# Sparse attention: three groups of index products stand one head later among the query products

## The chip, the cores and the metric

The kernel runs on one core of a Trainium2 chip. The metric is the device time of one execution in microseconds, the median of several runs. Everything is float32; matrix products of the feed-forward stages are split into a rounded part and a rest (float32r), those of the stage that is changed are plain float32.

## The reference, cut to what matters

The model is a small hybrid network on 512 tokens and 16 meta tokens (528 in all, `TOK`): a differential-attention layer, a sparse-attention layer, a layer of state-space scan, dilated attention and cross attention, with feed-forward blocks between. The change lies in the sparse attention. An index score of every query and key is made from 8 small heads, the 128 best keys of each query are kept, and 16 heads attend to these alone:

```python
act = jax.nn.relu(jnp.einsum("bqhd,bsd->bqhs", qi, k_idx) * IDX_DIM ** -0.5)
score = jnp.einsum("bqh,bqhs->bqs", wi, act).astype(jnp.float32)
score = jnp.where(cid[None, :] <= cid_q[:, None], score, NEG_INF)
_, sel = lax.top_k(score, k_sel)
kv = gather(c_kv, sel)
...
logits = (jnp.einsum("bqhr,bqkr->bqhk", qa, kv).astype(jnp.float32) * B_KV_RANK ** -0.5
          + jnp.swapaxes(bias, -1, -2))
p = jax.nn.softmax(jnp.where(valid[:, :, None, :], logits, NEG_INF), axis=-1)
```

The absorbed queries `qa` are `c_q @ w_uq`, 256 numbers for each of 16 heads, normed. The kernel doesn't gather: it adds a mask of minus 1e30 to the logits of the keys that were not chosen.

## The kernel before, in words

The stage is `dsa_stage`; its second half, `latent_heads` (line 1521 on), is the block that is changed. Each engine has its own program, written out by hand, and they wait for each other by semaphores. There is no scheduler: the order of the Python loops is the order on each engine.

Three kinds of work stand interleaved on TensorE in the loop over the 16 heads:

- **Query products** (`query(hd)`, L1604): four products of 128x512 with the weights of one head, which SyncE loads into one of three slots (L1577) as soon as the query three heads before is done. ScalarE takes them (`take_query`): a square (L1721) and two scaled copies (L1723). GpSimd adds the two halves of the square (L1591), and TensorE sums that over partitions (`sums`, L1611), one head later.
- **Index products** (`index_scores(n)`, L1620), 40 of them, called products 0 to 39 here. The 512 queries are four tiles of 128 with 144, 272, 400 and 528 visible keys. Tiles 0, 1 and 2 have 8 products each (0 to 7, 8 to 15, 16 to 23), one for each index head; tile 3 has 16 (24 to 39), since its 528 keys are two pieces of 264. Product n goes to one of three PSUM banks, so it waits for relu n-3.
- **Value products** (`values(n)`, L1629), ten of them, after the loop.

ScalarE applies the relu to each index product (`relu(n)`, L1713), in the same places between its queries as TensorE. The relus have four slots, so relu n waits for accumulation n-4. VectorE accumulates (L1789 the first of a piece, L1792 the others), product by product, in order of n. After the last product of a tile it selects the tile's 128 best keys: 16 rounds of finding eight maxima (L1800) and striking them out (L1802), then one operation that turns what is left into a mask (L1804). It reaches the first accumulation of the next tile only after that. After the fourth selection it computes `mean_u` (L1810); ScalarE takes its root (L1767), and behind that root on ScalarE stand all value products but the first two (L1734). The values have two PSUM banks, so a value product waits for ScalarE to have taken the one two before. The loop of the heads' softmax begins with the first transposition (L1654), after the last value.

Where the index products stand among the heads is one table, `INDEX_AT`: for a head, the range of products that TensorE issues ahead of that head's query, and that ScalarE takes ahead of taking it. Both engines read it:

```python
for hd in range(B_HEADS):
    for n in range(*INDEX_AT.get(hd, (0, 0))):
        index_scores(n)      # relu(n) in ScalarE's program
    query(hd)                # take_query(hd) there
    if hd:
        sums(hd - 1)         # TensorE alone
```

VectorE's program doesn't read the table.

Of the kernel before, what the change touches and what calls it, by code (L numbers as in the profile page):

```python
# [92 lines left out]
def build(nc, x_t, meta_t, mem_t, bias_onehot, dil_onehot, rel_bias, dil_table, gains, wi, wo, w_out,  # L93
# [3 lines left out]
    with top:  # L97
# [1230 lines left out]
        def dsa_stage():  # L1328
            with ExitStack() as st:
                mix = sb(st, "b_mix", [P, KC, SEQ])  # L1330
                bw = sb(st, "b_bw", [P, HEADS, TOK])
                ckv = sb(st, "b_ckv", [P, 2, TOK])
                vals = sb(st, "b_vals", [P, QT, B_HEADS * 64])
                valm = sb(st, "b_valm", [META, B_HEADS * 64])
                mb = sb(st, "b_mb", [P, QT, TOK])
                g_lat = sb(st, "b_g_lat", [P, 3, 2])
                early = sb(st, "b_work", [P, EARLY])
                widx = sb(st, "b_widx", [P, QT, IDX_HEADS])
                eps_q = sb(st, "b_eps_q", [P, QT])
                uv = mix[:, 0:4, :].rearrange("p k t -> p (k t)").rearrange("p (h n) -> p h n", h=B_HEADS)  # L1340
                c_bw, uq0, uq1, uq2, uv_there = sems(st, "b_")
                uq_there = [uq0, uq1, uq2]
                with ExitStack() as s2:
                    latents(s2, ckv, g_lat, widx, eps_q, uv, bw, c_bw, early, uq_there, uv_there)
                with ExitStack() as s2:
                    latent_heads(s2, ckv, vals, valm, g_lat, widx, eps_q, mb, mix, uv, bw, c_bw, early, uq_there, uv_there)
# [174 lines left out]
        def latent_heads(st, ckv, vals, valm, g_lat, widx, eps_q, mb, mix, uv, bw, c_bw, early, uq_there, uv_there):  # L1521
# [25 lines left out]
            jobs, of_tile = [], []  # L1547
            for i in range(QT):
# [3 lines left out]
                jobs += [(i, hd, a, b) for hd in range(IDX_HEADS) for a, b in cuts]  # L1552
            of_tile.append(len(jobs))
            AHEAD = 4
            INDEX_AT = {0: (0, of_tile[1]), 2: (of_tile[1], of_tile[1] + AHEAD), 3: (of_tile[1] + AHEAD, of_tile[2]),
                        5: (of_tile[2], of_tile[2] + AHEAD), 7: (of_tile[2] + AHEAD, of_tile[3]),
                        10: (of_tile[3], of_tile[3] + AHEAD), 11: (of_tile[3] + AHEAD, of_tile[3] + 9),
                        12: (of_tile[3] + 9, len(jobs))}
            VALUES_FIRST = 2
            I_BANK = (4, 5, 6)  # L1560
            V_BANK = (5, 6)
# [10 lines left out]
            with nc.Block() as block:  # L1572
# [23 lines left out]
                def _(pe):  # L1596
# [18 lines left out]
                    def index_scores(n):  # L1615
                        i, hd, a, b = jobs[n]
                        hs = slice(64 * (hd % 2), 64 * (hd % 2) + 64)
                        if n >= 3:
                            pe.wait_ge(relued, 1 + n - 2)
                        pe.matmul(acc[:, I_BANK[n % 3], 0:b - a], qidx[hs, hd // 2, i * P:(i + 1) * P],  # L1620
                                  kidx[hs, a:b], start=True, stop=True).then_inc(i_mm, 1)
# [48 lines left out]
                    for hd in range(B_HEADS):  # L1670
                        for n in range(*INDEX_AT.get(hd, (0, 0))):
                            index_scores(n)
# [34 lines left out]
                def _(act):  # L1707
                    def relu(n):
                        _, _, a, b = jobs[n]
                        act.wait_ge(i_mm, 1 + n + 1)  # L1710
                        if n >= 4:
                            act.wait_ge(i_added, 1 + n - 3)
                        act.activation(act_r[:, n % 4, 0:b - a], acc[:, I_BANK[n % 3], 0:b - a], ACT.Relu,  # L1713
                                       scale=64 ** -0.5).then_inc(relued, 1)
# [45 lines left out]
                    for hd in range(B_HEADS):  # L1760
                        for n in range(*INDEX_AT.get(hd, (0, 0))):
                            relu(n)
# [1547 lines left out]
```

## Time and profile before

| | |
|---|---|
| median of 3 runs | 3623.39 us (3623.25 to 3624.80) |
| the profiled execution | 3632.25 us |
| its span, first to last instruction | 3630.5 us |
| mean granted TensorE clock | 0.986 of full |
| TensorE busy | 3514.6 us, 97% of the span |
| VectorE busy | 1747.6 us, 48% |
| ScalarE busy | 1331.9 us, 37% |
| GpSimd busy | 594.8 us, 16% |

PE is TensorE, PEld its loads of weights, DVE VectorE, ACT ScalarE, POOL GpSimd, SP SyncE. Times in the trace are microseconds from the start of the span. A busy share is a mean over stages that have different limits, so it doesn't say what a change in one stage is worth; for that the stage itself is read in order of time. A timeline row merges instructions that follow each other without a gap; a bracket at its end gives the idle time of the engine just before it, and what ended that. TensorE's instructions of one float32 product show as two records, so a query of four products is a row of x8. The ends of matmuls are modelled, and a row can overlap the next by a few hundredths.

### The profile page before, as it was taken

The numbers are of one execution on the slowest core, as the hardware profiler recorded it, in microseconds if no ns is written. First come the engines' busy times: TensorE is split into PE (matmuls) and PEld (weight loads), VectorE is DVE, ScalarE is ACT, GpSimd is POOL, SyncE is SP. The second block draws the span as 40 slices with busy tenths as digits, with TensorE's granted clock in tenths as the row PEclk, the third lists the DMA queues.
The fourth block names the chain that finished last, engine by engine and source line by source line (L and its number), as shares of the span: only waits on it lengthen the run. The fifth ranks groups of instructions, "written<-read, shape, count | busy, mean of one in ns | idle before, by whom it ended". The sixth has DMA issues, their size and how long they took to land. (4 is left out here: it accounts for less than half of the span.)

```text
span 3630.5 us, 51394 instructions
## 1 busy us (share of the span) xinstructions
PE 3514.6 (97%) x20338; PEld 2953.8 (81%) x20338; DVE 1747.6 (48%) x2511; ACT 1331.9 (37%) x1845; POOL 594.8 (16%) x656
## 2 busy tenths in 40 slices
PE   8999999999999999999999999999989999899998
PEld 7999977799999999854547888888866777678886
DVE  5443377554434443267635443544369643544433
ACT  4332366443323332134524432343231243334421
POOL 0000122200000000011005755530032323320000
PEclk9999999899999999999999999999999999999999
DMA  4322411022222222300013233332234521322222
GB/s 167 141 85 88 137 53 53 21 102 92 82 87 99 92 82 87 133 30 27 1 38 114 98 109 124 126 110 88 86 133 140 151 59 53 134 99 104 96 91 79
DMA packets 124082, 334.91 MB, mean 92 GB/s; under 512 B 15192, under 2 KB 58456, under 8 KB 107957
## 3 DMA queue, kind: packets, MB, share of 16 engines
q1 hardware_dynamic: 120884, 324.90, 26.3%
q0 software_dynamic: 3072, 8.39, 0.6%
q8 instruction: 72, 1.18, 0.1%
q14 instruction: 54, 0.43, 0.0%
HBM read 316.36 MB, written 25.40 MB: 94 GB/s over the span
## 5 line engine op out<-in xcount | busy, mean ns | idle before, releaser
L371 PE MATMUL acc<-fb_xh,fb_wh 128*128 128x264 f32 x1408 | 287.7, 285 | 3.2 <-DVE fb_wl L554 3.2
L371 PE MATMUL acc<-fb_xl,fb_wh 128*128 128x264 f32 x1408 | 287.9, 286 | 0.0
L371 PE MATMUL acc<-fb_xh,fb_wl 128*128 128x264 f32 x1408 | 287.5, 286 | 0.0
L371 PE MATMUL acc<-fd_xh,fd_wh 128*128 128x512 f32 x704 | 275.6, 391 | 3.2 <-DVE fd_wl L554 3.2
L371 PE MATMUL acc<-fd_xl,fd_wh 128*128 128x512 f32 x704 | 274.5, 390 | 0.0
L371 PE MATMUL acc<-fd_xh,fd_wl 128*128 128x512 f32 x704 | 274.4, 390 | 0.0
L446 ACT ACTIVATE fb_wh<-fb_raw 128x2048 fp32r<-128x2048 f32 (+1 forms) x74 | 124.7, 1686 | 284.6 <-PE acc L430 172.2
L371 PEld LDWEIGHTS acc<-fb_xh,fb_wh 128*128 128x128 f32 x1408 | 219.9, 189 | 3.6 <-DVE fb_wl L554 3.4
L371 PEld LDWEIGHTS acc<-fb_xl,fb_wh 128*128 128x128 f32 x1408 | 219.1, 189 | 0.0
L371 PEld LDWEIGHTS acc<-fb_xh,fb_wl 128*128 128x128 f32 x1408 | 218.7, 189 | 0.0
L549 DVE TENSOR_TENSOR fb_wl<-fb_raw,fb_wh 128x2048 fp32r<-128x2048 f32 (+1 forms) x74 | 148.3, 2004 | 142.1 <-ACT fb_wh L446 141.1
L549 DVE TENSOR_TENSOR fd_wl<-fd_raw,fd_wh 128x2048 fp32r<-128x2048 f32 (+1 forms) x74 | 152.6, 2062 | 130.7 <-ACT fd_wh L446 129.6
L446 ACT ACTIVATE fd_wh<-fd_raw 128x2048 fp32r<-128x2048 f32 (+1 forms) x74 | 124.8, 1686 | 247.1 <-PE acc L430 156.6
L446 ACT ACT_TABLE_LOAD x60 | 77.0, 1283 | 298.5 <-PE acc L371 298.4
L1591 POOL TENSOR_TENSOR b_work<-b_work 128x512 f32<-128x512 f32 x16 | 20.7, 1292 | 945.0 <-ACT b_work L1721 945.0
L788 POOL TENSOR_TENSOR fa_wl<-fa_raw,fa_wh 128x1024 fp32r<-128x1024 f32 x30 | 71.1, 2375 | 635.2 <-ACT fa_wh L1030 635.2
L371 PEld LDWEIGHTS acc<-fd_xh,fd_wh 128*128 128x128 f32 x704 | 132.5, 188 | 31.9 <-DVE fd_wl L554 4.0
L371 PEld LDWEIGHTS acc<-fd_xl,fd_wh 128*128 128x128 f32 x704 | 132.6, 188 | 27.9 <-issue 0.5
L371 PEld LDWEIGHTS acc<-fd_xh,fd_wl 128*128 128x128 f32 x704 | 132.5, 188 | 27.9
L371 PE MATMUL acc<-fa_xh,fa_wh 128*128 128x264 f32 x704 | 144.6, 287 | 7.3 <-DVE fa_wl L554 7.3
L646 DVE SCALAR_TENSOR_TENSOR h<-acc,h 128x264 f32<-128x264 f32 (+1 forms) x72 | 35.1, 516 | 231.3 <-PE acc L430 231.3
L371 PE MATMUL acc<-fa_xl,fa_wh 128*128 128x264 f32 x704 | 144.7, 287 | 0.0
(556 smaller groups left out, 9131.9 us busy)
## 6 DMA issues: line engine op xcount, KB each, us to landing
fb_raw<-wi_dram SPq DMA_DIRECT2D x42, 1024.0 KB, 4.8
fd_raw<-wi_dram SPq DMA_DIRECT2D x42, 1024.0 KB, 4.7
fb_raw<-wo_dram SPq DMA_DIRECT2D x32, 704.0 KB, 4.1
fd_raw<-wo_dram SPq DMA_DIRECT2D x32, 704.0 KB, 4.0
fa_raw<-wi_dram SPq DMA_DIRECT2D x20, 1024.0 KB, 4.8
ff_raw<-wi_dram SPq DMA_DIRECT2D x20, 1024.0 KB, 4.8
fa_raw<-a_qkv_dram SPq DMA_DIRECT2D x24, 512.0 KB, 4.3
m_raw<-gate_w_dram SPq DMA_DIRECT2D x24, 512.0 KB, 3.5
```

The source lines that it names most:

```text
L371: last = pe.matmul(acc[:, up_base(p, b) + 2 * a + q, 0:w], x[:, k, a, :], part[:, k, t0:t0 + w], start=k == 0 and part is xh and x is wv, ...
L446: act.activation(wh[:, b, 0:n_], raw[:, b, 0:n_], ACT.Copy).then_inc(rounded, 1)
L549: dve.tensor_tensor(wl[:, b, 0:n_], raw[:, b, 0:n_], wh[:, b, 0:n_].bitcast(F32), ALU.subtract).then_inc(split, 1)
L646: last = dve.scalar_tensor_tensor(hv, acc[:, down_base(p) + 2 * (c % 2) + q, 0:w], 0.5, hv, ALU.mult, ALU.add)
L788: pool.tensor_tensor(wl[:, c % RING, :], raw[:, c % RING, :], wh[:, c % RING, :].bitcast(F32), ALU.subtract).then_inc(split, 1)
L1591: pool.tensor_tensor(sq_sum[:, hd % 2, :], sq[:, hd % 2, 0, :], sq[:, hd % 2, 1, :], ALU.add).then_inc(added_sq, 1)
```

## The change

Three entries of the table get another key. Products 12 to 15 (the second half of tile 1) stand ahead of the query of head 4 instead of head 3, products 28 to 32 (tile 3) ahead of head 12 instead of 11, and products 33 to 39 ahead of head 13 instead of 12.

```diff
-            INDEX_AT = {0: (0, of_tile[1]), 2: (of_tile[1], of_tile[1] + AHEAD), 3: (of_tile[1] + AHEAD, of_tile[2]),
+            INDEX_AT = {0: (0, of_tile[1]), 2: (of_tile[1], of_tile[1] + AHEAD), 4: (of_tile[1] + AHEAD, of_tile[2]),
                         5: (of_tile[2], of_tile[2] + AHEAD), 7: (of_tile[2] + AHEAD, of_tile[3]),
-                        10: (of_tile[3], of_tile[3] + AHEAD), 11: (of_tile[3] + AHEAD, of_tile[3] + 9),
-                        12: (of_tile[3] + 9, len(jobs))}
+                        10: (of_tile[3], of_tile[3] + AHEAD), 12: (of_tile[3] + AHEAD, of_tile[3] + 9),
+                        13: (of_tile[3] + 9, len(jobs))}
```

On TensorE, around the queries of heads 2 to 4, the difference of the two orders. L1604 is a query, L1611 the sums of the head before, L1620 a group of index products:

```order
 L1604 MATMUL acc<-b_work 128x512 x4
 L1611 MATMUL acc<-ones,b_work 128x1 x4
-L1620 MATMUL acc<-b_work 128x272 x4
 L1604 MATMUL acc<-b_work 128x512 x4
 L1611 MATMUL acc<-ones,b_work 128x1 x4
+L1620 MATMUL acc<-b_work 128x272 x4
 L1604 MATMUL acc<-b_work 128x512 x4
 L1611 MATMUL acc<-ones,b_work 128x1 x4
```

Products 12 to 15 went behind query 3 and the sums of head 2; queries 2 and 3 now follow each other, and query 4 comes behind the group as query 3 did.

On ScalarE at the same place, where L1721 and L1723 take a query and L1713 are the relus:

```order
 L1721 ACTIVATE b_work<-acc 128x1024
 L1723 ACTIVATE l_q_all<-acc,b_g_lat 128x512 x2
+L1721 ACTIVATE b_work<-acc 128x1024
+L1723 ACTIVATE l_q_all<-acc,b_g_lat 128x512 x2
 L1713 ACTIVATE b_work<-acc 128x272 x4
 L1721 ACTIVATE b_work<-acc 128x1024
 L1723 ACTIVATE l_q_all<-acc,b_g_lat 128x512 x2
-L1721 ACTIVATE b_work<-acc 128x1024
-L1723 ACTIVATE l_q_all<-acc,b_g_lat 128x512 x2
 L1713 ACTIVATE b_work<-acc 128x400 x4
```

The four relus 12 to 15 stand behind the taking of query 3, not ahead of it; the relus of products 16 to 19 (400 columns) are where they were.

On TensorE, around the queries of heads 10 to 14:

```order
 L1604 MATMUL acc<-b_work 128x512 x4
 L1611 MATMUL acc<-ones,b_work 128x1 x4
+L1604 MATMUL acc<-b_work 128x512 x4
+L1611 MATMUL acc<-ones,b_work 128x1 x4
 L1620 MATMUL acc<-b_work 128x264 x5
 L1604 MATMUL acc<-b_work 128x512 x4
 L1611 MATMUL acc<-ones,b_work 128x1 x4
 L1620 MATMUL acc<-b_work 128x264 x7
-L1604 MATMUL acc<-b_work 128x512 x4
-L1611 MATMUL acc<-ones,b_work 128x1 x4
 L1604 MATMUL acc<-b_work 128x512 x4
 L1611 MATMUL acc<-ones,b_work 128x1 x4
```

Query 11 now stands ahead of products 28 to 32, query 12 between them and products 33 to 39, and three queries (13, 14, 15) follow the last index product instead of four. VectorE's, GpSimd's and SyncE's orders are the same in both kernels.

## Rows read from the trace of the kernel before

**Rows 1.** Windows: us, each engine's busy us and instructions, clock, DMA share, GB/s.

```profile
1580.00:1693.00 113.00, 102.48 (x364) 55.08 (x364) 91.71 (x243) 49.59 (x90) 20.68 (x16) 0.94 0.13 40
...
1706.00:1860.00 154.00, 151.74 (x684) 86.81 (x684) 94.76 (x308) 83.75 (x268) 0.00 (x0) 1.00 0.00 1
```

**Rows 2.** Waits from 1570 to 1700 us: total us, times, longest.

```profile
PE acc L1620 <- ACT b_work L1713: 10.4, 7, 5.9
...
ACT l_rq L1767 <- DVE l_mean_u L1810: 7.9, 1, 7.9
...
DVE b_mb L1792 <- ACT b_work L1713: 6.4, 1, 6.4
```

**Rows 3.** Timeline of TensorE's weight loads: start, us, instructions, [idle before, releaser].

```profile
1694.46 0.30 PEld L1629 LDWEIGHTS acc<-b_mix,b_ckv 128*128 128x128 f32 x2 [0.71 <-ACT b_vals L1734]
```

**Rows 4.** Timeline of TensorE, heads 0 to 3.

```profile
1579.35 2.44 PE L1620 MATMUL acc<-b_work 64*128 64x144 f32 x16 [0.93 <-PEq L1373]
1581.72 7.13 PE L1604 MATMUL acc<-b_work 128*128 128x512 f32 x16
...
1596.47 1.18 PE L1620 MATMUL acc<-b_work 64*128 64x272 f32 x6
1599.46 0.72 PE L1620 MATMUL acc<-b_work 64*128 64x272 f32 x2 [1.80 <-ACT b_work L1713]
1600.11 5.40 PE L1604 MATMUL acc<-b_work 128*128 128x512 f32 x8
```

**Rows 5.** Windows of TensorE alone: us, busy us and instructions, granted clock.

```profile
1600.60:1604.00 3.40, 3.40 (x5) 0.50 0.00 0
...
1651.90:1658.60 6.70, 6.69 (x10) 0.50 0.00 0
```

**Rows 6.** Timeline of TensorE, heads 7 to 13.

```profile
1622.10 1.61 PE L1620 MATMUL acc<-b_work 64*128 64x400 f32 x6
1624.05 0.94 PE L1620 MATMUL acc<-b_work 64*128 64x400 f32 x2 [0.34 <-ACT b_work L1713]
...
1644.88 1.15 PE L1620 MATMUL acc<-b_work 64*128 64x264 f32 x6
1651.91 1.70 PE L1620 MATMUL acc<-b_work 64*128 64x264 f32 x4 [5.88 <-ACT b_work L1713]
1653.54 6.22 PE L1604 MATMUL acc<-b_work 128*128 128x512 f32 x8
...
1664.13 3.70 PE L1604 MATMUL acc<-b_work 128*128 128x512 f32 x8
...
1668.48 3.68 PE L1604 MATMUL acc<-b_work 128*128 128x512 f32 x8
```

**Rows 7.** Timeline of ScalarE, the end of taking query 3.

```profile
1606.46 1.26 ACT L1723 ACTIVATE l_q_all<-acc,b_g_lat 128x512 f32<-128x512 f32 x2
```

**Rows 8.** Groups by line, 1579 to 1706 us: count, busy us, mean ns, idle before.

```profile
L1713 ACT ACTIVATE b_work<-acc 128x264 f32<-128x264 f32 (+3 forms) x40 | 14.3, 401 | 10.3 <-DVE b_mb L1789 6.1 <-PE acc L1620 2.7 <-DVE b_mb L1792 1.1
```

**Rows 9.** Timeline of VectorE: accumulations of tiles 1 to 3, and mean_u.

```profile
1599.00 4.07 DVE L1792 SCALAR_TENSOR_TENSOR b_mb<-b_work,b_widx,b_mb 128x272 f32<-128x272 f32 x7
...
1621.88 0.43 DVE L1789 TENSOR_SCALAR b_mb<-b_work,b_widx 128x400 f32<-128x400 f32 x1
...
1651.01 0.81 DVE L1789 TENSOR_SCALAR b_mb<-b_work,b_widx 128x264 f32<-128x264 f32 x2
1651.91 4.01 DVE L1792 SCALAR_TENSOR_TENSOR b_mb<-b_work,b_widx,b_mb 128x264 f32<-128x264 f32 x7
...
1693.41 0.22 DVE L1810 SCALAR_TENSOR_TENSOR l_mean_u<-acc,b_eps_q 128x64 f32<-128x64 f32 x1
```

**Rows 10.** Timeline of TensorE, the last eight value products.

```profile
1690.89 14.13 PE L1629 MATMUL acc<-b_mix,b_ckv 128*128 128x512 f32 x32
```

**Rows 11.** DMA issues, 1575 to 1700 us: KB each, median us to landing.

```profile
b_work<-b_uq_dram SPq DMA_DIRECT2D x13, 256.0 KB, 2.6
```

**Rows 12.** Timeline of GpSimd: two of the sixteen additions.

```profile
1622.53 1.64 POOL L1591 TENSOR_TENSOR b_work<-b_work 128x512 f32<-128x512 f32 x1 [3.05 <-ACT b_work L1721]
1629.76 1.28 POOL L1591 TENSOR_TENSOR b_work<-b_work 128x512 f32<-128x512 f32 x1 [5.59 <-ACT b_work L1721]
```

## The prediction, made before the changed kernel ran

> **What bounds the kernel now.** I read the page first, for the whole; then the windows, for the stretch that the edit touches; then the waits in it; last the timelines of TensorE, ScalarE, VectorE and GpSimd, because a change of order can only be costed in order of time. The edited block runs from about 1580 to 1706 us. Up to 1693 us TensorE is busy 102.48 of 113 us and VectorE 91.71 [rows 1]. Neither figure says which of them sets the end; the waits do. TensorE waits 10.4 us for ScalarE's relus; VectorE waits once, 6.4 us, for a relu; ScalarE waits once, 7.9 us, for `mean_u` [rows 2]. That last wait names the bound: `mean_u` stands behind VectorE's last selection, and ScalarE takes no value product but the first two before it. So VectorE's chain (40 accumulations and four selections, in order) ends this block, with TensorE close behind: the weight load of the first value product that needs a bank freed by ScalarE comes at 1694.46, and had waited just 0.71 us [rows 3]. From 1706 to 1860 us the heads repeat with TensorE busy 151.74 of 154 us, and no step there waits for a moment in time [rows 1]. A shift of the block's end therefore passes to the end of the kernel one to one.
>
> **Part 1, products 12 to 15, behind query 3.** Today products 12 to 14 are issued at 1596.47, ahead of VectorE: relu 12 needs a slot that accumulation 8 frees, that waits for the selection of tile 0, and TensorE stands still 1.80 us before product 15 [rows 4]. Then the granted clock reads 0.50 of full, 1.2 GHz, from 1600.60 to 1604.00 [rows 5], and query 3 takes 5.40 us [rows 4] where query 12 takes 3.70 at 2.4 GHz [rows 6]. Moved, query 3 starts at 1596.47 and ends at 1600.17; products 12 to 14 follow one query with its sums after its start, 4.35 us as from query 12 to 13 [rows 6], so at 1600.8. But ScalarE now has query 3 ahead of relu 12. It takes 2.21 us: from the query's end (1600.11 + 5.40 = 1605.51 [rows 4]) to 1607.72 [rows 7]. So relu 12 starts at 1602.4 at the latest; the step itself overlaps its neighbour a little, and with 0.40 us of its own, the mean of the forty relus [rows 8], I put its end at 1602.7. VectorE has finished its first four accumulations of tile 1 at 1600.75 (1599.00 plus three of the seven in 4.07 us [rows 9]). **It stands still 1.95 us where it did not stand still at all**, and selection 1 ends 1.95 us later. Product 15 starts at 1602.75 and query 4 0.65 us behind it, as query 3 today (1599.46 to 1600.11 [rows 4]), at 1603.4. Today it starts 0.65 us (4.35 - 3.70) behind query 3's end, at 1606.15; that is 2.75 us sooner. Only the next step could make use of that.
>
> **Part 2, what is late next: product 23, not itself moved.** TensorE reaches products 20 to 22 at 1619.35 instead of 1622.10 and is through 1.61 us later, at 1620.96 [rows 6]. Relu 20 needs accumulation 16, which follows selection 1: 1621.88 plus 0.43 today [rows 9], 1624.3 with the delay. With a relu of 400 columns and the hand-overs, 0.6 us by my estimate from that mean, product 23 starts at 1624.9, against 1624.05 [rows 6]. So the 1.80 us wait comes back as 3.9 us. The clock's price after it appears in no row of this length. The nearest: a first-product wait of 0.93 us that was followed by two queries in 7.13 us, full speed, price 0; the wait of 1.80, price 1.70 [rows 4, 6]; the wait of 5.88, where 6.70 us of work ran at 0.50, price 3.35 [rows 5, 6]. I take 1.70, the price of the nearer of the two that cost something, which makes TensorE 0.85 + 1.70 = 2.55 us late from there; ends 0 and 3.35.
>
> **Part 3, products 28 to 39.** Today products 28 to 30 are through at 1646.03, and TensorE then stands still 5.88 us because relu 28 waits for selection 2; query 11 then runs at the low clock [rows 5, 6], and VectorE waits its 6.4 us for relu 33 behind it [rows 2]. Moved, query 11 takes the place of that wait: it starts at 1644.88 + 2.55 = 1647.4, and products 28 to 30 run from 1651.8 to 1653.0. Selection 2 ends 1.95 us later, accumulation 24 starts at 1652.96 instead of 1651.01 [rows 9], relu 28 is done at 1653.85 (0.45 for the accumulation, 0.4 for the relu) and product 31 starts at 1653.9: a wait of 0.9 us. Query 12 starts at 1654.6 and, since the 0.93 us wait cost no clock, ends at 1658.3; ScalarE's 2.21 us and a relu of 0.4 bring accumulation 33 to 1660.9. VectorE was through with accumulation 32 at 1655.92 [rows 9], now at 1657.87, so it waits 3.05 us instead of 6.4. In sum **VectorE gains 3.3 us here and has lost 1.95**: its chain ends 1.35 us earlier, `mean_u` starts at 1692.05 instead of 1693.41 [rows 9]. If the 0.9 us wait did lower the clock, 1.70 comes on top.
>
> **Part 4, the end of the block.** Three queries stand behind product 39 instead of four. Query 13 starts at about 1662.75, not 1668.48 [rows 6], 5.7 us earlier, so the value products that start at 1690.89 [rows 10] start at 1685.2, and the first two of the eight are through at 1688.6. The next needs a bank that ScalarE empties only after `mean_u`: its weight load comes at 1694.46 - 1.35 = 1693.1. TensorE now stands still 4.5 us where it waited 0.71. Six values of 1.7 us each (eight in 14.13 with the 0.71 in them [rows 3, 10]) are left, at the clock found there. The price lies between the 1.70 behind the wait of 1.80 us and the 3.35 behind that of 5.88; I take the middle, 2.5.
>
> Sum: -1.35 + 2.5 = 1.15, **+1.2 us**. No instruction is added or removed; the orders of VectorE, GpSimd and SyncE stay. SyncE's loads of query weights are each issued when the query three before is done, and land in 2.6 us [rows 11], with two queries of 4.35 us between: I cost them at nothing, and if one did land late it would show as a wait before L1604.
>
> GpSimd meets VectorE: an addition took 1.64 us beside accumulations, 1.28 us otherwise [rows 12]. Moved, the addition of query 11 would run to about 1653.5, over accumulation 24 at 1652.96. I leave that out of the sum and put 0.36 (1.64 - 1.28) in the upper end.
>
> The Trainium skill says of this (SBUF — State Buffer, Who interferes with whom) that VectorE and GpSimd share one pair of ports, held by whoever starts first until its instruction ends, and that the other blocks. The lengthened addition agrees with it. By the rule accumulation 24 would wait the full 0.55 us and the sum would be about +1.7 instead of +1.2.
>
> **Against the runs.** The profiled execution took 3632.25 us, 8.9 above the median of 3623.39 (runs 3623.25 to 3624.80). I take the sum as a difference: 3633.4 for the profiled one, **3624.6 us** for the median. A measurement of this kernel can't tell less than about 0.2%, 7.2 us, from no change.
>
> **The rivals.**
> - *A, the forecast* (0.62): VectorE gains a little, the clock takes it back.
> - *B, the clock doesn't fall in front of the values* (0.18). For: 0.93 us cost nothing. Against: 4.5 us is far above the 1.80 that did. Then -1.35: 3622.0.
> - *C, every wait costs the high price* (0.13). 3.35 after part 2 brings products 28 to 32 about 0.8 us later, a lowered clock after them 1.70, the values 3.35: -1.35 + 0.8 + 1.70 + 3.35 = +4.5, 3627.9.
> - *D, the low clock lasts through all six values* (0.03), the one that is slower beyond doubt. Place: 1693 to 1706 us; each value takes 3.4 instead of 1.7, so 10.2 - 1.35 = +8.9, 3632.3. It decides when over 8.6 us of clock price fall in the values (7.2 + 1.35). For: after the 5.88 us wait the clock stayed low through 6.70 us of work. Against: that work began with small products; here it is dense, and after 1.80 us query 3 had the full clock back at 1604.00.
> - *E, TensorE, not VectorE, ends the block* (0.02). Then the waits of 1.80 and 5.88 and the prices behind them, 1.70 and 3.35, are all won: -12.7, 3610.7. Against: ScalarE's 7.9 us for `mean_u` [rows 2].
> - *F, the edit moves waits and nothing at the end* (0.02): 3623.4. The rows of the order do show it taking hold.
>
> **How the numbers follow.** The range runs from B less the scatter of the runs above their median (1.41), 3620.6, to C, 3627.9, with a little of the addition's 0.36: 3628.0. A, B, C and F lie inside, which is more than 8 in 10; the prices of the clock can't be bounded closer. All four lie within 7.2 us, so: faster by over 0.2% 0.02 (E), within it 0.95, slower 0.03 (D).
>
> **What would show it.** Right: VectorE waits about 2 us before an accumulation of tile 1; the longest wait of TensorE among the queries stands before product 23, 3 to 5 us; the 5.88 us wait is about 1; accumulation 33 starts near 1661; a new TensorE wait of 4 to 5 us in the value products, with a clock of 0.50 behind it; their end within 3 us of 1705.02 (1690.89 + 14.13). Wrong: accumulation 12 starts without a wait (part 1); `mean_u` over 1 us away from 1692.05 (parts 1 to 3); full clock behind the wait in the values (B); the values' end later by more than 5 us (D) or earlier by more than 3 (E).

## The result, and the profile after

The changed kernel took 3635.1 us, the median of 14 runs (3632.17 to 3639.21); the kernel before, 14 runs beside and ahead of it, took 3629.7 (3623.25 to 3632.28). The ratio is **1.0019, with a 95% interval of 1.0012 to 1.0026**: 4 to 9 us, about 7, slower (the two medians alone lie 5.4 us apart). The prediction was 3624.6 in a range of 3620.6 to 3628.0, a rise of 1.2. Part of that distance is no effect of the change: the three runs of before that the prediction went by lay at the bottom of what this kernel does. But 3623.39 times 1.0019 is 3630.3, and that is outside the range too.

The profiled execution of the changed kernel took 3635.97 us, its page says:

```profile
span 3634.3 us, 51394 instructions
...
PE 3517.9 (97%) x20338; PEld 2953.3 (81%) x20338; DVE 1749.2 (48%) x2511; ACT 1331.2 (37%) x1845; POOL 596.8 (16%) x656
```

The span is 3.8 us longer than in the profiled execution before, TensorE's busy time 3.3 us: the same products, more of them at the low clock. The waits of the block (us in total, times, longest), to be laid beside [rows 2]:

```profile
ACT l_rq L1767 <- DVE l_mean_u L1810: 12.2, 1, 12.2
...
DVE b_mb L1792 <- ACT b_work L1713: 9.2, 3, 6.0
...
PE acc L1620 <- ACT b_work L1713: 7.6, 7, 3.9
...
PE acc L1629 <- ACT b_vals L1734: 4.2, 1, 4.2
```

TensorE's waits for the relus fell from 10.4 to 7.6 us, and a new one of 4.2 stands in the values. VectorE waits 9.2 us in three places where it waited 6.4 in one. TensorE in order of time, the places of [rows 4, 6, 10]:

```profile
1624.51 1.70 PE L1620 MATMUL acc<-b_work 64*128 64x400 f32 x2 [3.91 <-ACT b_work L1713]
1626.13 6.50 PE L1604 MATMUL acc<-b_work 128*128 128x512 f32 x8
...
1655.05 1.20 PE L1620 MATMUL acc<-b_work 64*128 64x264 f32 x4 [0.68 <-ACT b_work L1713]
1656.18 5.14 PE L1604 MATMUL acc<-b_work 128*128 128x512 f32 x8
...
1688.12 3.68 PE L1629 MATMUL acc<-b_mix,b_ckv 128*128 128x512 f32 x8
1696.01 12.26 PE L1629 MATMUL acc<-b_mix,b_ckv 128*128 128x512 f32 x24 [4.20 <-ACT b_vals L1734]
1708.96 0.28 PE L1654 MATMUL acc<-ident,b_work 128*16 128x128 f32 x1 [0.69 <-ACT b_vals L1734]
```

The 1.80 us wait and the slow query 3 are gone; 3.91 us stand before product 23 instead, and query 7 takes 6.50. The 5.88 us wait before product 31 has become 0.68, and still query 12 behind it takes 5.14. The last six values take 12.26 us. VectorE, the places of [rows 9]:

```profile
1602.34 2.28 DVE L1792 SCALAR_TENSOR_TENSOR b_mb<-b_work,b_widx,b_mb 128x272 f32<-128x272 f32 x4 [1.91 <-ACT b_work L1713]
...
1655.03 2.83 DVE L1792 SCALAR_TENSOR_TENSOR b_mb<-b_work,b_widx,b_mb 128x264 f32<-128x264 f32 x5 [1.32 <-ACT b_work L1713]
1663.85 4.01 DVE L1792 SCALAR_TENSOR_TENSOR b_mb<-b_work,b_widx,b_mb 128x264 f32<-128x264 f32 x7 [5.98 <-ACT b_work L1713]
...
1694.96 0.23 DVE L1810 SCALAR_TENSOR_TENSOR l_mean_u<-acc,b_eps_q 128x64 f32<-128x64 f32 x1
```

The granted clock of TensorE (us, busy us and instructions, clock) in four stretches, to be laid beside [rows 5]:

```profile
1624.50:1631.80 7.30, 7.29 (x9) 0.50 0.00 0
1655.70:1659.10 3.40, 3.40 (x7) 0.50 0.02 5
1696.70:1700.10 3.40, 3.40 (x6) 0.50 0.00 0
1860.50:1863.90 3.40, 3.40 (x6) 0.50 0.00 0
```

The first three stand behind the three waits. The last was not expected: it lies at the end of the loop over the heads, 150 us behind the edit. TensorE's rows there in the changed kernel:

```profile
1858.10 0.27 PE L1654 MATMUL acc<-ident,b_work 128*16 128x128 f32 x1 [0.75 <-ACT b_mix L1757]
...
1859.64 1.15 PE L1664 MATMUL acc<-b_work,b_valm 16*64 16x512 f32 x2 [0.83 <-ACT b_work L1752]
1860.72 3.93 PE L1666 MATMUL acc<-b_work,b_vals 128*64 128x512 f32 x8
1864.58 3.70 PE L1702 MATMUL acc<-b_mix,b_work 128*128 128x512 f32 x8
```

And in the kernel before:

```profile
1854.86 0.27 PE L1654 MATMUL acc<-ident,b_work 128*16 128x128 f32 x1 [0.75 <-ACT b_mix L1757]
...
1856.39 1.07 PE L1664 MATMUL acc<-b_work,b_valm 16*64 16x512 f32 x2 [0.83 <-ACT b_work L1752]
1857.39 2.37 PE L1666 MATMUL acc<-b_work,b_vals 128*64 128x512 f32 x8
```

The same two waits, 0.75 and 0.83 us, stand in both. Before, the clock stays up behind them and the products of L1666 take 2.37 us; now they take 3.93. From the first transposition to the output product (L1702) it is 153.98 us before and 155.62 now.

### The profile page after: what moved, and what is told of

The parts are those of the page before. It is cut to its first block and busy times, and to the rows that moved or that the text cites. A ratio compares the mean times of both kernels' runs of the same rounds, so it can differ in the third digit from the quotient of the medians.

```text
span 3634.3 us, 51394 instructions
## 1 busy us (share of the span) xinstructions
PE 3517.9 (97%) x20338; PEld 2953.3 (81%) x20338; DVE 1749.2 (48%) x2511; ACT 1331.2 (37%) x1845; POOL 596.8 (16%) x656
```

## The experiments

Theory 1: the loss is the low clock, behind the new waits and at the end of the loop. Theory 2: only VectorE's chain up to `mean_u` counts. All kernels of one group ran on the same chip beside runs of the kernel before; ratios are to those. To compare profiles I measure from the first index product: before, `mean_u` starts at 114.06 us and the first transposition at 126.36; in the changed kernel 115.89 and 129.89. The whole stretch from the first index product to the start of the output product (L1702), called the stage here, takes 280.34 us before and 285.51 in the changed kernel.

**The change again, and its two halves.** Three kernels: the changed one as it is, products 12 to 15 moved alone, products 28 to 39 moved alone. The rows of the table that count, its ranges written out:

```diff
 e0: no difference to the changed kernel
 e1, tile 1 alone
+ ..., 2: (8, 12), 4: (12, 16), 5: (16, 20), 7: (20, 24), 10: (24, 28), 11: (28, 33), 12: (33, 40)
 e2, tile 3 alone
+ ..., 2: (8, 12), 3: (12, 16), 5: (16, 20), 7: (20, 24), 10: (24, 28), 12: (28, 33), 13: (33, 40)
```

> The changed kernel, unaltered, on the chip of the three runs beside it. Theory 1 (the clock): the block from 1580 to 1709 us is longer than before by 1.5 us on VectorE's chain (mean_u) and by 1.7 to 3.4 us of low clock behind the new wait in the values, and where the low stretches fall differs from execution to execution; so 4 to 7 us over before, a ratio of 1.001 to 1.002, and executions that differ among each other by 3 us or more. Theory 2 (only VectorE's chain counts, the clock is hidden): 1 to 2 us over before, 1.0003 to 1.0006. In the profile both expect a wait of about 4 us before product 23 and one of 4 to 5 us in the values.

> Only products 12 to 15 moved (head 3 to 4); 28 to 39 stay as before. VectorE waits 1.9 us before accumulation 12 and the wait of 3.9 us before product 23 comes. Selection 2 ends about 1.9 us later, so the wait before product 31 stays, about 5 us, with the low clock behind it, and accumulation 33 starts 1 to 2 us later than the 1662.28 of before. Theory 1: +1.5 to +4 us over before (VectorE's chain, more when the clock is low behind both waits); the values keep their 0.7 us wait. Theory 2: +1.5 to +2. If the whole loss of the change sat in this part: +5 to +7.

> Only products 28 to 39 moved (heads 11, 12 to 12, 13); 12 to 15 stay at head 3. The 1.80 us wait before product 15 stays; the wait before product 31 falls from 5.9 to about 1.5 us; VectorE's wait before accumulation 33 from 6.4 to 3 to 5 us, so mean_u starts 1.6 to 3.3 us earlier than 1693.41. TensorE stands still 4 to 6 us in the values. Theory 1: the clock behind that wait, 1.7 to 3.4 us, takes it back: between -2 and +2 us against before, ratio 0.9995 to 1.0005. Theory 2: the full 1.6 to 3.3 us are gained, 0.9991 to 0.9996.

Measured: the change again 1.0019 (1.001 to 1.0028), tile 1 alone 1.0007 (0.9998 to 1.0016), tile 3 alone **1.0016** (1.0007 to 1.0025). The change again falls as theory 1 had it. Its profile is a second one of the changed kernel, and its low stretches fall otherwise: query 12 runs at the full clock behind the same wait of 0.68 us, and the products at the end of the loop take 4.53 us.

```profile
1655.70 1.25 PE L1620 MATMUL acc<-b_work 64*128 64x264 f32 x4 [0.68 <-ACT b_work L1713]
1656.89 3.70 PE L1604 MATMUL acc<-b_work 128*128 128x512 f32 x8
...
1860.37 4.53 PE L1666 MATMUL acc<-b_work,b_vals 128*64 128x512 f32 x8
```

Its stage takes 283.50 us. Tile 1 alone has a stage 1 us longer than before, less than the 1.5 to 4 expected; its ratio can't be told from 1. Tile 3 alone is a miss of both theories: this half was to gain. Its TensorE rows:

```profile
1650.40 1.69 PE L1620 MATMUL acc<-b_work 64*128 64x264 f32 x4 [1.96 <-ACT b_work L1713]
1652.03 6.02 PE L1604 MATMUL acc<-b_work 128*128 128x512 f32 x8
...
1692.76 13.00 PE L1629 MATMUL acc<-b_mix,b_ckv 128*128 128x512 f32 x24 [4.22 <-ACT b_vals L1734]
```

The 5.88 us wait shrank to 1.96, but query 12 behind it took 6.02 us, nearly as slow as query 11 before (6.22); `mean_u` starts at 114.26, nothing is gained on VectorE, and the values pay for their new wait. The first transposition comes at 129.01, 2.65 us later than before, and the head loop, with a low stretch at its end, takes 155.65. So a wait made shorter by four microseconds cost nearly the same in this profile. It is one draw: in e7 below, the same up to that place, query 12 took 4.65 us behind the same 1.96.

**ScalarE takes three values ahead of waiting for `mean_u`.** This takes the wait in the values away, in the changed kernel, with the rest of it unaltered:

```diff
+                    for n in range(VALUES_FIRST, VALUES_FIRST + 3):
+                        take_values(n)
                     act.wait_ge(u_mean, 2)
                     act.activation(rq[:, :, :], mean_u[:, :, :], ACT.Sqrt).then_inc(u_root, 1)
-                    for n in range(VALUES_FIRST, len(v_jobs) - 3):
+                    for n in range(VALUES_FIRST + 3, len(v_jobs) - 3):
                         take_values(n)
```

> The changed kernel, with ScalarE taking three value products (the third to fifth) ahead of waiting for mean_u, not behind it. TensorE then has no wait of 4 us in the values and no low clock there; its eight values end at about 1688.1 + 13.8 = 1702, and the first transposition comes at about 1702.6 instead of 1708.96. Theory 1: 5 to 7 us less than the changed kernel, so between 3 us less than before and 1 more, ratio 0.999 to 1.0003. Theory 2, with the end set by mean_u and what follows it on VectorE and ScalarE whatever TensorE does: like the changed kernel within 1.5 us, since mean_u stays at 1694.96.

Measured: 0.9997 (0.9988 to 1.0006). The eight values run in one row:

```profile
1686.01 13.98 PE L1629 MATMUL acc<-b_mix,b_ckv 128*128 128x512 f32 x32
1700.67 0.28 PE L1654 MATMUL acc<-ident,b_work 128*16 128x128 f32 x1 [0.69 <-ACT b_vals L1734]
```

`mean_u` stands at 115.63, as late as in the changed kernel, and yet the first transposition comes at 123.44, 6.45 us earlier than there, and the loop takes 153.98. Theory 2 is out: `mean_u` sets the end only because ScalarE holds the values back behind it.

**The waits filled, not removed.** Products whose result nobody reads keep TensorE computing through a wait; every order and every wait for another engine stays.

```diff
 e4, in values(n), ahead of the wait for ScalarE
+                        if n == 4:
+                            for _ in range(6):
+                                pe.matmul(acc[:, 4, 128:512], ones[:, :], q_all[:, 0, 0:384], start=True, stop=True)
 e6, beside that in index_scores(n), ahead of the wait for the relu
+                        if n == 23:
+                            pe.wait_ge(q_ev, 1 + 1)
+                            for _ in range(5):
+                                pe.matmul(acc[:, 7, 128:512], ones[:, :], q_all[:, 0, 0:384], start=True, stop=True)
```

> The changed kernel with six more products of 128x384 (their result unused) ahead of the value product that waits 4.2 us for ScalarE, so that TensorE computes through most of that wait. The wait for ScalarE and every other order stay. Theory 1 (it is the low clock behind the wait that costs): no stretch at 0.50 in the values, the first transposition 1.7 us or more earlier (128.2 us after the first index product instead of 129.9), and if the low stretch at the end of the head loop, seen in all three profiles that had one in the values and in none that had not, follows from the first, that one goes too and the loop takes 153.98 us instead of 155.6: in sum 2 to 4 us less than the changed kernel, ratio to before 1.0005 to 1.0013. Theory 2 (it is the wait and not the clock): the time of the changed kernel, 1.0019, or more by what the added products take. If the low stretch at the loop's end has nothing to do with the values, it is still there in the profile.

> As the run before, with five more such products ahead of product 23 too, inside its wait of 3.9 us. Query 7 then takes 3.70 us instead of 4.8 to 6.5, VectorE doesn't wait for relu 28, and mean_u starts 1 to 3 us earlier than the 115.9 (113 to 115) us after the first index product. Theory 1: 1 to 3 us less than with the values' wait filled alone, ratio to before 0.9998 to 1.0008. Theory 2: like the changed kernel, 1.0019. In both the waits of 3.9 and 4.2 us are filled, not gone, so no gain beyond before's time by more than 1 us.

Measured: the values' wait filled **1.0000** (0.9991 to 1.0009), both filled 1.0004 (0.9995 to 1.0013). TensorE with the values' wait filled (L1628 are the added products; line numbers have moved by three):

```profile
1688.03 4.03 PE L1628 MATMUL acc<-l_q_all,ones 128*128 128x384 f32 x12
1692.41 10.57 PE L1632 MATMUL acc<-b_mix,b_ckv 128*128 128x512 f32 x24 [0.35 <-ACT b_vals L1737]
...
1854.35 1.07 PE L1667 MATMUL acc<-b_work,b_valm 16*64 16x512 f32 x2 [0.83 <-ACT b_work L1755]
1855.34 2.37 PE L1669 MATMUL acc<-b_work,b_vals 128*64 128x512 f32 x8
```

The wait for ScalarE is as long as it was, 4.03 us of unused products and 0.35 of standing still; the six values take 10.57 us instead of 12.26, and at the end of the loop the clock stays up (2.37 us, 153.97 for the loop), behind the same 0.83 us wait. In the values the loss goes with the low clock, not with the wait. Only part of the change's loss is gone, though: the stage takes 282.09 us in this profile, and the 1.0000 has an interval of 3 us to either side. Filling product 23's wait as well gave nothing more, against what I expected: query 7 took 3.70 us, `mean_u` came at 112.86, but query 10 now took 5.40 us and query 13, behind the last index products, 6.39. The low clock stood behind other short waits. And with `mean_u` three microseconds earlier, the added products in the values lay only in part inside a wait. The values follow them without one:

```profile
1689.89 4.03 PE L1632 MATMUL acc<-l_q_all,ones 128*128 128x384 f32 x12
1693.76 10.46 PE L1636 MATMUL acc<-b_mix,b_ckv 128*128 128x512 f32 x24
```

`mean_u` stands at 1689.99 here. In the kernel before, the first value held back by it started 1.05 us behind `mean_u` (1694.46 against 1693.41), so by my estimate some 2.7 us of these products were a cost of the remedy itself.

**The end of the loop.** The same remedy there, in the changed kernel and in the one before, and a delay in the one before:

```diff
 e9 (on the changed kernel) and e10 (on the kernel before), ahead of the two last waits of the head loop
+                        if g == LAST - 1:
+                            pe.matmul(acc[:, 4, 128:512], ones[:, :], q_all[:, 0, 0:384], start=True, stop=True)
                         pe.wait_ge(weights, 1 + g + 1)
...
+                        if hd == B_HEADS - 1:
+                            pe.matmul(acc[:, 4, 128:512], ones[:, :], q_all[:, 0, 0:384], start=True, stop=True)
                         pe.wait_ge(pt_ready, 1 + NT * (hd + 1))
 e12 (on the kernel before), ahead of the head loop
                     pe.wait_ge(v_ev, 1 + len(v_jobs))
+                    for _ in range(4):
+                        pe.matmul(acc[:, 6, 128:512], ones[:, :], q_all[:, 0, 0:384], start=True, stop=True)
```

> The changed kernel with one more product of 128x384 (result unused) ahead of each of the two short waits of TensorE at the end of the head loop (0.75 and 0.83 us, in the kernel before too). Theory 1 (part of the change's loss is a second low stretch, there): no low stretch at the loop's end, the loop takes 153.98 us instead of 155.6 to 156.6, and the time is 1.7 to 2.6 us less than the changed kernel's: ratio to before 1.0012 to 1.0015. The wait and the low clock in the values stay. Theory 2 (the stretch at the loop's end is without weight, the whole loss stands in the values): 1.0019.

> The kernel before with the same two products at the loop's end. Its profile, like all seven that had no low stretch in the values, had none at the loop's end. Theory 1: nothing to win there, the time of before within 1 us, 0.9997 to 1.0003. If executions of before have that stretch as often as those of the changed kernel, which would make it no part of the change's loss, then 0.9994 or less.

> The kernel before with four products of 128x384 (2.56 us at 2.4 GHz, result unused) between the last value and the first transposition: the head loop starts about 2.6 us later and TensorE has no more idle time than before. If it is the moment at which the loop ends that decides whether its two short waits lower the clock, a low stretch shows at its end as in the changed kernel, and the time is 2.6 + 1.7 = 4.3 us more, 1.0012. If it takes a low stretch in the values for that, none shows and the time is 2.6 us more, 1.0007.

Measured: 1.0008 (0.9999 to 1.0017), 0.9998 (0.9989 to 1.0007) and 1.0011 (1.0002 to 1.002). With the loop's end filled the loss is smaller by about half, but the two intervals overlap, so the time alone doesn't show it; in the profile the loop is back at 153.97 us, with the low stretch in the values still there. The kernel before has no gain from it that can be told. And in a delayed kernel before, without one idle moment more, the stretch is there (L1688 are the added products):

```profile
1700.30 2.85 PE L1688 MATMUL acc<-l_q_all,ones 128*128 128x384 f32 x8 [0.69 <-ACT b_vals L1736]
...
1852.82 1.72 PE L1664 MATMUL acc<-b_work,b_valm 16*64 16x512 f32 x2 [0.83 <-ACT b_work L1754]
1854.47 4.53 PE L1666 MATMUL acc<-b_work,b_vals 128*64 128x512 f32 x8
```

4.53 us instead of 2.37, and 155.95 us for the loop. So it takes no low stretch in the values and no new wait. The time of e12 (between 1.0002 and 1.002) fits both expectations; the profile decides. Over the profiles: the low stretch at the loop's end is present in the three that had one in the values and an unfilled end (two of the changed kernel, one of tile 3 alone) and in the delayed one; it is absent in the other eight with an unfilled end (before, e1, e3, e4, e6, e7, e8, e11) and in the two where the end is filled (e9, e10). The moment of the two waits, counted from the first index product, doesn't sort them: the stretch is there with the loop's start at 126.93 (e0), 127.63 (e12), 129.01 and 129.89 us, and not with 126.36 (before), 127.34 (e1), 127.78 (e6) and 128.12 (e4). What decides is not shown.

**The order on ScalarE alone, and a faster kernel.** The kernel before with ScalarE's values ahead of `mean_u` (e11); tile 3 alone moved and that order (e7); that with two filling products ahead of products 15 and 31 (e8):

```diff
 e11: the edit of e3 on the kernel before;  e7: the table of e2 and the edit of e3
 e8: e7, and in index_scores(n)
+                        if n in (15, 31):
+                            pe.wait_ge(q_ev, 1 + 1)
+                            for _ in range(2):
+                                pe.matmul(acc[:, 7, 128:512], ones[:, :], q_all[:, 0, 0:384], start=True, stop=True)
```

> The kernel before, index products where they were, with ScalarE taking three value products ahead of waiting for mean_u. Its values wait only 0.71 us, so with theory 1 the gain is that 0.71 us at most: ratio 0.9997 to 1.0001. Theory 3 (the order on ScalarE alone, not the place of the products, makes the kernels with the root behind the values fast): 0.9992 as with tile 3 moved.

> Products 28 to 39 moved, 12 to 15 left at head 3, and ScalarE takes three value products ahead of waiting for mean_u. Theory 1: as with all three groups moved, the values run without a wait; they start at 107.4 us after the first index product as with tile 3 moved alone, so the first transposition comes at 107.4 + 13.8 + 0.8 = 122 us instead of 126.4 and the head loop takes 153.98: 4 us less than before, ratio 0.9988. Theory 2 (mean_u sets the end): mean_u starts at 114.3 us as before, so no gain, 1.000.

> The run before with two more products of 128x384 ahead of product 15 and two ahead of product 31, inside their waits of 1.80 and 1.96 us. Theory 1: query 3 and query 12 take 3.70 us (5.40 and 6.02 without), the values start 2.3 us earlier than without the two behind query 12's, mean_u starts near 112 us after the first index product: 6 us less than before, ratio 0.9982 to 0.9988. If the clock falls all the same, as the run before. Theory 2: 1.000.

Measured: e11 0.9998 (0.9989 to 1.0007), e7 0.9992 (0.9983 to 1.0001), e8 **0.9990** (0.9981 to 0.9999). The order on ScalarE alone gives nothing that can be told; its interval doesn't exclude theory 3, but the profiles speak against it: the first transposition comes at 124.73 us in e11 and at 124.82 in e10, which has the old order there. With tile 3 moved as well, the move pays in the profile: the first transposition comes at 120.75 us in e7, 4 earlier than in e11, though the interval of e7's time reaches 1. e8 is the one kernel here whose interval lies below 1; it can't be told from e7, and its stage is 0.5 us longer than e7's in the profiles. It gained less than expected because queries 7 and 10 took 5.40 us each. The filling is not needed for that: in e10, the kernel before up to there with nothing filled, query 3 ran at the full clock too, and queries 7 and 10 took 5.40 us as well. TensorE of e10:

```profile
1598.92 0.72 PE L1620 MATMUL acc<-b_work 64*128 64x272 f32 x2 [1.81 <-ACT b_work L1717]
1599.57 3.70 PE L1604 MATMUL acc<-b_work 128*128 128x512 f32 x8
...
1623.10 0.94 PE L1620 MATMUL acc<-b_work 64*128 64x400 f32 x2 [1.62 <-ACT b_work L1717]
1623.97 5.40 PE L1604 MATMUL acc<-b_work 128*128 128x512 f32 x8
```

In both, TensorE came 1.7 us earlier to product 23 and waited 1.6 us there instead of 0.34. Against the changed kernel, e7 and e8 are about 0.3% faster, by their ratios to before.

## Why the prediction was wrong

*What bounds the kernel.* Right in part. `mean_u` does open the values, but e3 shows that it is a bound by the order on ScalarE, not by VectorE's work.

*Part 1.* Right to some hundredths: 1.91 us of VectorE's wait against 1.95, and TensorE ahead by the amount worked out. Alone it costs 1 us in the profile (e1). But the price of 1.70 us behind the wait of 1.80, which parts 1, 2 and 4 go by, isn't fixed: in e10, the same kernel up to there, the wait of 1.81 cost nothing.

*Part 2.* The wait, 3.91 against 3.9, is right. The clock's price was 3.65 us (half of the 7.30 at 0.50) where I took 1.70 between ends of 0 and 3.35, so it lay above the upper end. In the second profile of the same kernel query 7 took 4.84 us.

*Part 3.* **This step failed: it priced the wait before product 31 at nothing.** I argued that 0.93 us had cost no clock in [rows 4], so query 12 would run at 3.70 us; it took 5.14, and accumulation 33 waited 5.98 us instead of 3.05. TensorE, late by part 2's price, also made VectorE wait 1.32 us for relu 28. So `mean_u` came at 115.89 us after the first index product and not at 112.70 (1692.05 - 1579.35). In the second profile, where the clock held there, it came at 112.92; in e3, e4 and e9, with the same products moved, query 12 took 4.81 to 5.01 us and `mean_u` came at 115.6 to 115.8. A single row in which a short wait cost nothing was no bound. The length of the wait, 0.68 us against 0.9, agrees by luck: I had it end with selection 2, but VectorE was the one that waited, and TensorE came last.

*Part 3 again: the execution that was compared.* I took the gain of 1.35 us from one execution of before, in which query 11 took 6.22 us behind the 5.88 us wait [rows 6]. In e11 and e12, which are the kernel before up to that place, it took 4.71 and 4.74; TensorE and VectorE of e11, whose first index product starts at 1573.22 (VectorE's line numbers have moved by two):

```profile
1645.80 1.70 PE L1620 MATMUL acc<-b_work 64*128 64x264 f32 x4 [5.88 <-ACT b_work L1713]
1647.43 4.71 PE L1604 MATMUL acc<-b_work 128*128 128x512 f32 x8
...
1685.81 0.23 DVE L1812 SCALAR_TENSOR_TENSOR l_mean_u<-acc,b_eps_q 128x64 f32<-128x64 f32 x1
```

`mean_u` stands at 112.5 to 112.6 us in e11, e12 and, by another way (a wait of 2.75 us and query 11 in 5.09), e10, 1.5 earlier than in the profile the prediction rested on. Against those, part 3 as predicted gains nothing.

*The addition on GpSimd.* The 0.55 us that the rule of the Trainium skill (SBUF — State Buffer, Who interferes with whom) would have added for accumulation 24 was not seen in the first profile: there the addition of query 11 ran from 1653.64 us for 1.26, almost all of it in the 1.32 us in which VectorE stood waiting for relu 28, so the two hardly overlapped. In the second (e0) they did. The addition began while accumulation 24 ran, and accumulations 24 and 25 took 1.68 us together instead of 0.81 [rows 9], almost all of it in 25, while the addition kept its 1.26. That one engine waits and the other isn't slowed agrees with the rule. VectorE and GpSimd of e0:

```profile
1654.03 1.68 DVE L1789 TENSOR_SCALAR b_mb<-b_work,b_widx 128x264 f32<-128x264 f32 x2
...
1654.29 1.26 POOL L1591 TENSOR_TENSOR b_work<-b_work 128x512 f32<-128x512 f32 x1 [3.05 <-ACT b_work L1721]
```

It cost nothing there: accumulation 33 still stood 3.31 us waiting for relu 33.

*Part 4.* The wait was 4.20 us (4.5 worked out), its price 1.69 (12.26 against 10.57), where I took 2.5; with tile 3 alone moved it was 2.43 (13.00). Right in kind, too high in size for this execution.

*"A shift of the block's end passes one to one."* **This failed too:** the loop behind the block was priced at nothing. It took 1.64, 1.67 and 2.59 us longer in the three profiles with the unfilled wait in the values and the loop's end unfilled (the changed kernel, tile 3 alone, the changed kernel again). I had the two waits of 0.75 and 0.83 us before me in the trace and gave them no price, because the clock stayed up behind them in that execution.

In the two profiles the account closes. `mean_u` came 3.19 us later than worked out, the values cost 0.81 less and the loop 1.64 more: 4.0 on top of 1.15, and the stage is 5.17 us longer than before.

An estimate over several profiles: -1.35 + 2.5 becomes 1.5 (the execution of before) + 2.5 (`mean_u`, a mean of 115.2 us over the five profiles that have all three groups moved and product 23's wait unfilled, less 112.7) - 1.35 + 1.7 (the values) + 2.0 (the loop's end), +6.4 us. The ratio says 4 to 9, so a change of 0.19% could be told from none here, against the 0.2% that I had named as the least. Rival C, 4.5, came nearest, but had nothing at the loop's end. D was rightly small: the six values took 12.26 us, not twice 10.57.

*What stays open.* Which of the short waits lowers the clock in a given execution: the same waits of 0.68, 0.75, 0.83 and 1.8 us did and didn't. How often each stretch falls in a given kernel isn't known from one or two profiles each. The runs of before spread from 3620 to 3634 us over all chips, with the first three at the lower end. In the profiles little of that lies in the stage (280.34 us in the profile of before, 278.80 in e10). The first index product, ahead of which all kernels are alike, starts between 1573.2 and 1581.3 us in the fourteen profiles, and what follows the start of the output product takes 1768.6 to 1772.2 us. What makes it there was not looked into.

## What to carry to other kernels

Where the granted clock can fall behind a wait, as TensorE's did here, price the wait together with the clock behind it, and as a range that begins with the shortest wait in the stage: one profile shows one draw of where the low stretches fall. Before moving work to where it "arrives earlier", ask what that engine will stand still for next; here an engine that came 2.5 to 5.5 us early met a bank held back by an unrelated wait on another engine, and paid for having hurried. A new order on the third engine, ScalarE, took that wait away and with it the loss (e3, 1.0019 to 0.9997).

## What the runs showed of the hardware that was not expected

A wait of 0.68 us was followed by a granted clock of 0.50 in one profile of the changed kernel (query 12 in 5.14 us), and by the full clock in another (3.70). Two waits of 0.75 and 0.83 us at the end of the head loop left the clock up in the kernel before (2.37 us for the products of L1666) and were followed by 0.50 in e12, the same kernel with 2.85 us of dense products ahead of the loop (4.53 us). A wait of 1.8 us was followed by 0.50 before (query 3 in 5.40 us) and by the full clock in e10, the same kernel up to there (3.70). When one wait was filled or cost nothing, the low stretch could stand behind others (e6: query 10 in 5.40 us, query 13 in 6.39; e8 and e10: queries 7 and 10 in 5.40 each).

An addition on GpSimd that began while VectorE's accumulation 24 ran held accumulation 25 back by 0.87 us and was not slowed itself (e0: 1.68 us for the two instead of 0.81; the addition 1.26).
